# Hybrid decoder trunk on eight cores: the last up-projection piece evicted by ScalarE alone, second norms of the late pieces re-timed

**Profile.** One profiled execution on the slowest core, in us unless ns is written; L12 is line 12 of the kernel. 1 busy time (PEld: TensorE's weight loads), 2 busy tenths in 40 slices (PEclk: granted clock), 3 DMA queues, 4 the chain that ended last, 5 costly groups with the idle time before them and its releaser, 6 DMA issues.

```text
span 1119.4 us, 21206 instructions; the slowest of 8 cores (1113.7 to 1119.4 us)
## 1 busy us (share of the span) xinstructions
PE 1031.3 (92%) x6728; PEld 536.2 (48%) x6728; DVE 693.1 (62%) x1225; ACT 498.3 (45%) x851; POOL 473.9 (42%) x420
## 2 busy tenths in 40 slices
PE   1389999999999999988699999999999999999993
PEld 1135454445454554544244547555555555554561
DVE  0176955578888888863699764454445444445765
ACT  1176966667777777730333552013201310123455
POOL 2151110156676676643277641444444440012432
PEclk9998999999999999999899999999999999999996
DMA  9995343335353355289864093366666642200113
GB/s 147 245 224 102 127 101 102 95 79 97 78 105 67 81 107 88 68 159 255 181 206 106 4 151 90 78 125 120 123 123 123 123 97 38 39 4 1 76 76 150
DMA packets 93850, 122.03 MB, mean 109 GB/s; under 512 B 9824, under 2 KB 71392, under 8 KB 92208
## 3 DMA queue, kind: packets, MB, share of 16 engines
q0 software_dynamic: 18032, 45.33, 26.2%
q1 hardware_dynamic: 75712, 75.37, 23.4%
HBM read 139.43 MB, written 26.83 MB: 149 GB/s over the span
## 4 chain that ended last, share of the span: by engine, by line
PE 78%; DMA 8%; issue 4%; DVE 4%; ACT 3%; POOL 1%; DVEq 0%; ACTq 0%; SPq 0%; POOLq 0%
PE PS L36 70%; DVE s_W L1093 2%; DMA s_W<-sts 2%; DMA s_RG<-w_xbc 2%; PE PS L503 2%; PE PS L502 2%; DMA s_YS<-x 2%; DMA ncs<-s_W 2%; DMA s_RG<-w_ada 2%; ACT s_W L716 1%; ACT s_U L716 1%; PE PS L457 1%; PE PS L677 1%; PE PS L454 1%; PE PS L512 1%
## 5 line engine op out<-in xcount | busy, mean ns | idle before, releaser
L36 PE MATMUL PS<-s_U,s_RG 128*128 128x512 bf16 (+1 forms) x1424 | 272.6, 338 | 5.6 <-DVE s_U L1090 4.1
L716 ACT ACTIVATE s_W<-PS 128x512 f32<-128x512 f32 (+5 forms) x288 | 165.2, 612 | 165.6 <-PE PS L36 121.5
L1534 POOL TENSOR_TENSOR s_W<-s_W 128x512 bf16<-128x512 f32 (+2 forms) x112 | 164.4, 1486 | 104.9 <-ACT s_W L716 97.0
L36 PE MATMUL PS<-s_YC,s_U 128*128 128x512 bf16 (+3 forms) x911 | 190.8, 346 | 7.1 <-ACT s_W L716 4.0
L1093 DVE SCALAR_TENSOR_TENSOR s_W<-PS,s_mod,s_W 128x512 f32<-128x512 f32 (+3 forms) x192 | 124.9, 659 | 115.5 <-PE PS L36 101.2
L1093 DVE SCALAR_TENSOR_TENSOR s_W<-s_W,s_vecs 128x1024 f32<-128x1024 f32 (+1 forms) x136 | 147.3, 1087 | 50.9 <-ACT s_W L716 42.2
L36 PEld LDWEIGHTS PS<-s_U,s_RG 128*128 128x128 bf16 x1424 | 115.5, 98 | 128.1 <-issue 9.8
L36 PE MATMUL PS<-s_YS,s_U 128*128 128x512 bf16 (+3 forms) x872 | 154.9, 333 | 1.9 <-DVE s_YS L1085 1.9
L716 ACT ACTIVATE s_BC<-PS 128x512 f32<-128x512 f32 (+3 forms) x81 | 41.3, 510 | 228.6 <-PE PS L36 223.4
L36 PE MATMUL PS<-s_YS,s_RG 128*128 128x512 bf16 (+3 forms) x792 | 138.3, 331 | 0.0
L36 PEld LDWEIGHTS PS<-s_YC,s_U 128*128 128x128 bf16 x911 | 85.1, 98 | 87.6 <-issue 13.1
(11 more groups left out here) (186 smaller groups left out, 1152.2 us busy)
## 6 DMA issues: line engine op xcount, KB each, us to landing
s_RG<-w_ada POOLq DMA_DIRECT2D x24, 512.0 KB, 5.6
s_W<-x SPq DMA_DIRECT2D x5, 2048.0 KB, 15.7
zd<-s_W SPq DMA_DIRECT2D x32, 256.0 KB, 2.3
s_W<-zd SPq DMA_DIRECT2D x32, 256.0 KB, 3.7
s_RG<-w_cv POOLq DMA_DIRECT2D x24, 256.0 KB, 6.8
s_YS<-sts SPq DMA_DIRECT2D x12, 512.0 KB, 6.8
yT<-s_W SPq DMA_DIRECT2D x3, 2048.0 KB, 6.7
s_RG<-sts SPq DMA_DIRECT2D x11, 512.0 KB, 8.9
```

What stands on the lines that cost most here:

```text
L36: last = pe.matmul(out, lhsT=l, rhs=m, start=(i == 0), stop=(i == len(pairs) - 1))
L716: A = lambda out, in_, func=AF.Copy, **kw: act.activation(out=out, in_=in_, func=func, **kw)
L1534: return pool.tensor_tensor(out=out, in0=in0, in1=in1, op=op)
```

**Starting point.**

- time, median of 3 runs: 1124.34 us (1122.88 to 1124.66)
- the profiled execution's own time; its span: 1121.55 us; 1119.4 us
- spans of the eight cores: 1113.7 to 1119.4 us
- busy: TensorE, VectorE, ScalarE, GpSimd: 1031.3, 693.1, 498.3, 473.9 us
- TensorE busy of 15 us, 1045 to 1060 and 1060 to 1075: 14.87 and 14.81 us
- TensorE busy of 15 us, 1075 to 1090: 13.11 us
- TensorE busy of 12 us, 1090 to 1102: 8.56 us

**Computes.**

```python
x = layer_norm(ALPHA * x + (1 + g1) * m, ln1_g, ln1_b)
v = x * (1 + sc2) + sh2
hid = jnp.square(jax.nn.relu(jnp.einsum('bld,df->blf', v, w_up)))       # 1024 -> 4096
x = layer_norm(ALPHA * x + (1 + g2) * jnp.einsum('blf,fd->bld', hid, w_down), ln2_g, ln2_b)
```

**Modification.** For the eight "u" steps of piece 4, ScalarE writes the ReLU and then squares it into s_YS itself, with a semaphore of its own (a_h); VectorE skips these steps. Waits on VectorE's count are renumbered by vf. Piece 1's variance stands behind step 10 instead of 12 and its scaling behind 12 and 14 instead of 13 and 15; its gain and bias come two blocks per step. Piece 2's second centring stands behind step 6 instead of 7, its variance behind 12 instead of 14, its scaling behind 14 and 15 instead of 16 and 18, with the gain and bias behind 15 and 17. Piece 3's variance, which stood behind step 7, comes behind the mean of piece 4, and its Ln and Exp stand ahead of piece 4's squares.

```diff
@@ -166,7 +166,7 @@
         mm_o, v_x = sem("mm_o"), sem("v_x")
         l_acc, p_mu, v_ce, a_sq, p_var, a_rst, v_scl, a_v, l_b, a_y = (
             sem(n) for n in ("l_acc", "p_mu", "v_ce", "a_sq", "p_var", "a_rst", "v_scl", "a_v", "l_b", "a_y"))
-        mm_f, a_rl, v_f, l_y, v_y = sem("mm_f"), sem("a_rl"), sem("v_f"), sem("l_y"), sem("v_y")
+        mm_f, a_rl, v_f, l_y, v_y, a_h = sem("mm_f"), sem("a_rl"), sem("v_f"), sem("l_y"), sem("v_y"), sem("a_h")
 
         ring = [RG[:, i * 2048:(i + 1) * 2048] for i in range(5)]
         r3 = lambda ap, c: ap.rearrange("p (k c) -> p k c", c=c)
@@ -281,9 +281,10 @@
         e0 = [max(i for i, o in enumerate(SEQ) if o[0] == "d" and o[1] == 3 and o[3] == r) for r in range(5)]
         es0 = SEQ.index(("ds", 3, 0, 0))
         D_MEAN = (2, 4, 4, 3)
-        D_CEN = ((3, 5), (5, 7), (5, 7), (4, 5))
-        D_VAR = (9, 12, 14, 7)
-        D_SCL = ((11, 13), (13, 15), (16, 18), None)
+        D_CEN = ((3, 5), (5, 7), (5, 6), (4, 5))
+        D_VAR = (9, 10, 12, None)
+        D_SCL = ((11, 13), (12, 14), (14, 15), None)
+        D_Y = ({d: (d - 12,) for d in range(12, 20)}, {13: (0, 1), 14: (2, 3), 15: (4, 5), 16: (6, 7)}, {15: (0, 1, 2, 3), 17: (4, 5, 6, 7)}, {})
         bank_var = lambda r: pb[7] if r < 4 else pb[rot[(32 + NSEQ) % 6]]
 
         def piece4(r, a):
@@ -300,6 +301,8 @@
         ups = [j for j, o in enumerate(SEQ) if o[0] in ("u", "us")]
         up_no = {j: i for i, j in enumerate(ups)}
         up_seq = lambda i: ups[i]
+        by_act = lambda j: SEQ[j][0] == "u" and SEQ[j][1] == 3 and SEQ[j][3] == 4
+        vf = lambda j: sum(1 for i in range(j + 1) if not by_act(i))
 
         def pe_program(pe):
             pe.wait_ge(c_act, 1)
@@ -615,8 +618,10 @@
 
             def f_out(j):
                 kind, q, f, i = SEQ[j]
-                if j >= 6:
-                    pe.wait_ge(v_f, j - 5)
+                if j >= 6 and by_act(j - 6):
+                    pe.wait_ge(a_rl, up_no[j - 6] + 1)
+                elif j >= 6:
+                    pe.wait_ge(v_f, vf(j - 6))
                 else:
                     pe.wait_ge(v_x, 26 + j + 1)
                 if kind == "u":
@@ -642,11 +647,14 @@
                 elif kind == "d":
                     t0, n = span(SEQ[j])
                     f_wait(fb(q, 1, f // 2))
-                    pe.wait_ge(v_f, h_done[q, i])
+                    if q == 3 and i == 4:
+                        pe.wait_ge(a_h, 8)
+                    else:
+                        pe.wait_ge(v_f, vf(h_done[q, i] - 1))
                     w = fslot(fb(q, 1, f // 2))
                     mm(pe, bank_f(j)[:, 0:n], [(wcol(w, kk, f % 2), YSv[:, kk, t0:t0 + n]) for kk in range(8)]).then_inc(mm_f, 1)
                 else:
-                    pe.wait_ge(v_f, hs_done)
+                    pe.wait_ge(v_f, vf(hs_done - 1))
                     for kd in range(8):
                         f_wait(fb(q, 1, kd // 2))
                         w = fslot(fb(q, 1, kd // 2))
@@ -662,7 +670,7 @@
                 else:
                     pe.wait_ge(l_acc, 62)
                     pe.matmul(pb[0][:, 0:n], lhsT=ones, rhs=lsum[:, 0:n], start=True, stop=False)
-                    pe.wait_ge(v_f, NSEQ)
+                    pe.wait_ge(v_f, vf(NSEQ - 1))
                     pe.matmul(pb[0][:, 0:n], lhsT=ones, rhs=Xt[3][:, 7, t0 % 512:t0 % 512 + n], start=False, stop=True).then_inc(p_mu, 1)
 
             def ln2_var(r):
@@ -707,9 +715,10 @@
                 for r in range(4):
                     if j == e0[r] + D_MEAN[r]:
                         ln2_mean(r)
-                    if j == e0[r] + D_VAR[r]:
+                    if D_VAR[r] and j == e0[r] + D_VAR[r]:
                         ln2_var(r)
             ln2_mean(4)
+            ln2_var(3)
             ln2_var(4)
 
         def act_program(act):
@@ -1015,16 +1024,22 @@
                 A(X, X, AF.Identity, scale=vecs[:, V_L2G + kk:V_L2G + kk + 1], bias=vecs[:, V_L2B + kk:V_L2B + kk + 1]).then_inc(a_y, 1)
 
             for j in range(NSEQ):
-                kind, q, f, i = SEQ[j]
+                kind, q, f, _ = SEQ[j]
                 if kind in ("u", "us"):
                     i = up_no[j]
                     n = 128 if kind == "us" else span(SEQ[j])[1]
                     act.wait_ge(mm_f, j + 1)
                     if i == 0:
                         act.wait_ge(s_r, 128)
-                    if i >= 2:
-                        act.wait_ge(v_f, up_seq(i - 2) + 1)
+                    if i >= 2 and by_act(up_seq(i - 2)):
+                        act.wait_ge(a_h, f - 1)
+                    elif i >= 2:
+                        act.wait_ge(v_f, vf(up_seq(i - 2)))
                     A(rl[i % 2][:, 0:n], pb[rot[(32 + j) % 6]][:, 0:n], AF.Relu).then_inc(a_rl, 1)
+                    if by_act(j):
+                        t0 = span(SEQ[j])[0]
+                        act.wait_ge(a_rl, i + 1)
+                        A(YSv[:, f, t0:t0 + n], rl[i % 2][:, 0:n], AF.Square).then_inc(a_h, 1)
                 if j == 3:
                     act.wait_ge(v_smp, 16)
                     act.wait_ge(p_smp, 1)
@@ -1062,16 +1077,11 @@
                     for a in range(2):
                         if d == D_CEN[r][a] + 1:
                             ln2_sq(r, a)
-                    if d == D_VAR[r] + 1:
+                    if D_VAR[r] and d == D_VAR[r] + 1:
                         ln2_rstd(r)
-                    if r < 2 and D_SCL[r][0] < d <= D_SCL[r][0] + 8:
-                        ln2_y(r, d - D_SCL[r][0] - 1)
-                    if r == 2 and d == 17:
-                        for kk in range(4):
-                            ln2_y(2, kk)
-                    if r == 3 and d == 6:
-                        for kk in range(4, 8):
-                            ln2_y(2, kk)
+                    for kk in D_Y[r].get(d, ()):
+                        ln2_y(r, kk)
+            ln2_rstd(3)
             ln2_sq(4, 0)
             ln2_sq(4, 1)
             ln2_rstd(4)
@@ -1431,7 +1441,9 @@
             for j in range(NSEQ):
                 kind, q, f, i = SEQ[j]
                 src = pb[rot[(32 + j) % 6]]
-                if kind == "u":
+                if by_act(j):
+                    pass
+                elif kind == "u":
                     t0, n = span(SEQ[j])
                     dve.wait_ge(a_rl, up_no[j] + 1)
                     tt(YSv[:, f, t0:t0 + n], src[:, 0:n], rl[up_no[j] % 2][:, 0:n], ALU.mult).then_inc(v_f, 1)
@@ -1717,7 +1729,7 @@
             def sum2(r, kd):
                 t0, n = PIECES[r]
                 X = lambda k: Xt[t0 // 512][:, k, t0 % 512:t0 % 512 + n]
-                pool.wait_ge(v_f, e0[r] - 7 + kd + 1)
+                pool.wait_ge(v_f, vf(e0[r] - 7 + kd))
                 if kd == 0:
                     return
                 if kd == 1:
```

**Forecast.** TensorE was taken to set the pace near the end, released by a VectorE and ScalarE chain. 3.5 + 1.5 - 2.5 - 1.8 + 1.2 = +1.9 us gave 1126.2 us, 8 times in 10 between 1122.6 and 1128.8.

**Outcome.** Change in run time: +0.26%.

The changed kernel takes 1127.54 us (median of 8 runs) against 1124.36 us (8 runs) of the kernel before. The ratio is 1.0026, with a 95% interval of 1.0015 to 1.0037: 2.9 us slower, 1.7 to 4.2 us by the interval. Two of its eight executions were in a slow state (1181.58 and 1143.25 us, one die at a lower granted clock), and the ratio compares the others. The profiled execution took 1127.66 us, its slowest core (core 2) has a span of 1125.4 us, and the eight spans run from 1118.5 to 1125.4 us.

A forecast was written before the change was run, and what follows sets the result against it.

The forecast's parts named there:

- The stall ahead of piece 1's variance: Before the second half of piece 1's variance: TensorE stands about 3.5 us for the piece's second square, carried to piece 2's mean.
- 1.5 us for a lower clock behind the stall: In the products after the new gap at piece 1's variance: TensorE runs at a lower clock, costing another 1.5 us.
- 2.5 us of credit for the evictions on ScalarE and piece 2's earlier scaling: In the late pieces: the 1.50 us stall, slow variance and delay of piece 3's centring go; 2.5 us net of ScalarE's backlog.
- 1.8 us of credit for taking piece 3's variance off the path of the last product: Ahead of the last mean: 4.6 us of waits and work leave, but the Pool sum bounds it; about 1.8 us back.
- 1.2 us of cost for that variance with its Ln and Exp ahead of the last squares: Ahead of the last square: 1.2 us of variance plus 0.83 of Ln and Exp, less what centring hides, cost about 1.2 us.

**Why the prediction was right in its total, and where two of its terms were wrong.**

The kernel became slower because piece 1's variance was placed two products earlier than the square that it reads could be ready. TensorE stood 3.58 us between the two halves of that variance on all eight cores, and ran slower for a while behind it on seven of them (a mean granted clock of 0.89 to 0.94 between the two means, 1.00 on the eighth core): from piece 1's mean to piece 2's took 28.70 us instead of 24.02. With that variance and its scaling alone put back, the kernel's ratio to the kernel before went from 1.0026 to 0.9989, which is 4.2 us; with that variance alone moved, the kernel before became 6.3 us slower. No other part of the change costs time by itself as far as the runs reach.

The forecast was 1126.2 us, 1.9 us slower, within 1122.6 to 1128.8 us. Measured were 1127.54 us, 2.9 us slower by the ratio.

- **The stall ahead of piece 1's variance, forecast at 3.5 us and carried on to piece 2's mean.** Right. It was read from two facts: the square ended only as the variance began, and nothing upstream of it changed. The wait measured 3.58 us. On the core that kept its full clock the way between the two means grew from 24.02 to 27.15 us, 3.1 us: TensorE had only 0.4 us of slack there.
- **1.5 us for a lower clock behind the stall.** Right in kind. On seven cores of the changed kernel that way was 28.49 to 29.77 us against the 27.15 us of the undisturbed core, 1.3 to 2.6 us more, 1.5 us in the mean of eight. The forecast took it from the slow matmuls behind a 1.50 us gap on the slowest core of the kernel before; that gap stood on all eight cores and was followed by a low clock on two. So the size came out partly by luck. Stall and clock together were forecast at 5.0 us and measured 4.7 us in the traces and 4.2 us in time.
- **2.5 us of credit for the evictions on ScalarE and piece 2's earlier scaling.** The size is about right, the place is not. The evictions alone cut the way from piece 2's mean to piece 3's from 18.39 to 16.18 us. The early scaling took that away again, because two operations of 2.28 us now stand in front of the last evictions, and piece 3's mean waited 2.48 us: 18.40 us, nothing won up to there. It paid behind that mean, where centring no longer had to wait: 10.77 us to the last mean with piece 1's variance alone moved, 8.64 us with all but piece 3's variance changed, 2.1 us. Piece 2's second centring and its variance were moved too and never put back alone, so their share is not shown.
- **1.8 us of credit for taking piece 3's variance off the path of the last product.** Wrong in size. With this variance alone put back, the way to the last mean was 8.64 us against 8.46, so the term measured 0.2 us in the mean of eight cores, and 0.7 us between cores that kept their full clock (8.34 and 7.62 us). The 2.49 us wait ahead of it in the profile before was mostly not the variance's price. VectorE's list in the kernel before, core 0, has the second scaling of piece 2 (L1085, at 1090.88) and two evictions ahead of piece 3's first centring (1093.86), whose mean had begun at 1089.85:

```profile
1090.88 2.28 DVE L1085 TENSOR_TENSOR s_W<-s_W,PS 128x2048 f32<-128x2048 f32 x1
1093.07 0.87 DVE L1093 SCALAR_TENSOR_TENSOR s_W<-PS,s_mod,s_W 128x256 f32<-128x256 f32 x2
1093.86 1.22 DVE L1093 SCALAR_TENSOR_TENSOR s_W<-PS,s_W 128x1024 f32<-128x1024 f32 x1
```

  Once the scaling was earlier, the wait was 0.45 us at most with the variance in its old place. The same wait had been counted in this credit and, as the delay of the centring, in the one before. What was left hardly counted either, because without the variance the last mean waited 1.4 to 2.1 us for GpSimd's sum, a bound that the forecast had named.
- **1.2 us of cost for that variance with its Ln and Exp ahead of the last squares.** Wrong: the cost was about 0.2 us, and the stretch got shorter. The variance took 1.04 us and ran while VectorE did the first of the last centrings, which had to come before the squares anyhow; from that centring's start to the squares took 1109.72 - 1108.12 = 1.60 us instead of 1103.46 - 1102.09 = 1.37 us. The way from the last mean to the end fell by 0.3 us against the run with the variance put back (17.69 and 18.01 us). That difference goes with the speed of the last four variance matmuls: where they took 0.60 us the way was 17.55 to 17.64 us (six cores of the changed kernel), where they took 0.91 or 1.01 us it was 17.96 to 18.10 us (the two others, and seven cores with the variance put back).

The two errors nearly cancel: 1.8 - 1.2 = 0.6 us forecast for moving piece 3's variance, 0.2 + 0.3 = 0.5 us in the means of the traces, and in time a ratio of 1.0026 with the move and 1.0025 without it, whose intervals of over 1 us to either side can't tell 0.5 us from nothing.

In time the parts are further off than the total. All of the change but piece 1's variance and scaling was forecast to win 2.5 + 1.8 - 1.2 = 3.1 us and won 1.2 us (0 to 2.5 us), though 2.4 us in the traces (71.98 to 69.55 us); ScalarE's evictions alone won 1.3 us. The stall with its clock was forecast at 5.0 us and measured 4.2 us. A loss and a gain that were both forecast too large make the total of 1.9 us against 2.9 us. It held because the largest term was read rightly, and in part by luck.

Two things stay open. The traces have 73.26 - 71.98 = +1.3 us from piece 1's mean to the end, and the timed runs +2.9 us with 1.7 as the lower bound; the same gap of about 1 to 2.5 us is there in each of the other variants, so the one profile of the kernel before may be of an execution with a longer end than usual, but no run tells that. And the cores of the changed kernel's profile reached piece 1's mean, ahead of which nothing was changed, at 1048.26 us on average against 1044.85 us; in the five other variants it was 1044.27 to 1045.75 us, so these 3.4 us are not put down to the change.

**What to carry to other kernels.**

On an engine that executes its list in order, moving an item up is free only as far as its input moves too: look at the end of the input in the profile and at the start of the item, and take the difference to the new place as a stall. Where the engine is busy almost without a gap it pays next to nothing back: 0.4 of 3.58 us here. Do not count a wait twice: before a wait's removal is credited to the item that waited, ask what delayed the releaser, because another part of the same change may already have removed that. When several schedule numbers move together, undo them one at a time; here one pair of them turned a gain of about 0.1% into a loss of about 0.3%.

**What the runs showed of the hardware.**

- The same wait of 3.58 us had different costs on different cores of one execution. These are the changed kernel's 11 us around it, core 2 and then core 6 (stretch, then busy time and instructions of TensorE, its weight loads, VectorE, ScalarE and GpSimd, then granted clock, DMA share, GB/s):

```profile
1059.00:1070.00 11.00, 7.42 (x27) 2.86 (x26) 4.93 (x7) 3.07 (x3) 2.15 (x2) 0.84 0.01 1
```

```profile
1057.50:1068.50 11.00, 7.42 (x35) 3.21 (x34) 6.61 (x8) 3.07 (x3) 3.44 (x3) 1.00 0.00 0
```

  Core 6 kept 2.4 GHz throughout and did the next sixteen matmuls in 3.62 us; core 2 fell for part of the stretch to the lower level, 1.2 GHz, at a mean of 0.84, and needed 4.90 us for them. The Trainium skill, "TensorE: Matmul & The Clock Gate", Part 1: The HAM clock gate, says of a kernel's start that how many matmuls run cold, at the lower level, varies from run to run for the same kernel. The traces show the same behind a stall late in the kernel, where the clock's share is a range and not a number: from 27.15 us without a loss to 29.77 us for the same stretch of the same program.
- A stretch of this schedule repeats to 0.02 us on all eight cores while TensorE is not disturbed (24.01 to 24.03 us between the two means before), although the cores arrive at it up to 6.5 us apart. Such a stretch resolves changes that the slowest core's span hides. Where the clock falls on some cores it does not: from piece 3's mean to the last mean of the changed kernel, two cores at a granted clock of 1.00 took 7.62 and 7.63 us and six at 0.80 to 0.82 took 8.56 to 8.98 us, so there cores at the same clock are to be compared and not means.
- ScalarE's square of 128x256 from SBUF right behind its ReLU of the same block cost 0.42 us, and the pair started every 0.78 us (1079.27, 1080.04, 1080.82 in the changed kernel), less than TensorE's 0.87 us for the eight matmuls that fill such a block, so one engine can evict both steps at TensorE's pace as long as nothing else stands in its list.
